# Attention queries and strided keys transposed by VectorE and ScalarE instead of TensorE

## The edit

The transposes of queries (all three groups) and of keys (the two strided groups) leave TensorE. VectorE turns the 32x32 blocks of z into zT, and ScalarE moves the blocks to their place in qT and kT with 16 copies of 32x256. qT and kT of the strided groups are now in the order of positions, and the score matmuls read every fourth column. The strided scores are worked in the block behind the values' block, two chunks in, and the value products in the next group's first block, three chunks in. The keys of the last group are transposed as before.

```diff
-        qTr, kTr = (m.rearrange("p m (r i) -> p m r i", r=RES) for m in (qT, kT))
+        qTr, kTr = (m.rearrange("p m (i r) -> p m r i", r=RES) for m in (qT, kT))
...
+        zT = [arena[:, 3072 + w * 1024:3072 + (w + 1) * 1024] for w in range(2)]
...
                     n0 = N_LOOP + g * 4
-                    chunks(n0, q0, 1, 0, CH)
-                    chunks(n0 + 1, q0 + 1, 0, 0, 5)
-                    head_transposes(0)
-                    chunks(n0 + 1, q0 + 1, 0, 5, CH)
+                    if g == 0:
+                        chunks(n0, q0, 1, 0, CH)
+                    else:
+                        chunks(n0, q0, 1, 0, 3)
+                        comp_values(comp - 1)
+                        chunks(n0, q0, 1, 3, CH)
+                    chunks(n0 + 1, q0 + 1, 0, 0, CH)
+                    if g < NCOMP:
+                        chunks(n0 + 2, q0 + 2, 1, 0, CH)
+                        chunks(n0 + 3, q0 + 3, 0, 0, 2)
+                        comp_scores()
+                        chunks(n0 + 3, q0 + 3, 0, 2, CH)
+                        continue
                     chunks(n0 + 2, q0 + 2, 1, 0, 5)
-                    head_transposes(1)
+                    key_transposes()
                     chunks(n0 + 2, q0 + 2, 1, 5, 7)
-                    if g < NCOMP:
-                        comp_scores()
-                        chunks(n0 + 2, q0 + 2, 1, 7, 8)
-                        chunks(n0 + 3, q0 + 3, 0, 0, 3)
-                        chunks(n0 + 3, q0 + 3, 0, 3, 7)
-                        comp_values()
-                        chunks(n0 + 3, q0 + 3, 0, 7, 8)
-                        continue
...
+                    def moved(which, first, last):
+
+                        act.wait_ge(turned, l * (2 * GROUPS - 1) + g * 2 + which + 1)
+                        for i in range(first, last):
+                            u, f = i // 4, i % 4
+                            mv_ = A((qT, kT)[which][f * 32:(f + 1) * 32].rearrange("p m (t u s) -> p u t m s", t=TT, u=4)[:, u],
+                                    zT[which][u * 32:(u + 1) * 32].rearrange("p (t m f s) -> p f t m s", t=TT, m=PAIRS, f=4)[:, f],
+                                    ACT.Copy)
+                        if last == 16:
+                            mv_.then_inc(qkT_act, 1)
...
                     take(n0 + 1, 1, z[:, 0, 0, :])
                     split(n0 + 1, 4, 8)
-                    transposed(0, qT, qTr)
-                    split(n0 + 2, 0, 4)
+                    for i in range(4):
+                        split(n0 + 2, i, i + 1)
+                        moved(0, 4 * i, 4 * i + 4)
                     take(n0 + 2, 0, z[:, 1, 0, :])
                     split(n0 + 2, 4, 8)
-                    transposed(1, kT, kTr)
+                    if g < NCOMP:
+                        split(n0 + 3, 0, 1)
+                        moved(1, 0, 8)
+                        split(n0 + 3, 1, 2)
+                        moved(1, 8, 16)
+                        split(n0 + 3, 2, 3)
+                        take(n0 + 3, 1, vS[:, 0])
+                        split(n0 + 3, 3, 6)
+                        comp_exponentials()
+                        split(n0 + 3, 6, 7)
+                        for i in range(4):
+                            split(*((n0 + 3, 7, 8) if i == 0 else (n0 + 4, i - 1, i)))
+                            comp_probs_moved(4 * i, 4 * i + 4)
+                        split(n0 + 4, 3, 4)
+                        continue
+                    keys_copied()
...
+                    def turn(which):
+
+                        dve.wait_ge(roped, qk + which + 1)
+                        V.transpose(zT[which], z[:, which].rearrange("p t c -> p (t c)")).then_inc(turned, 1)
...
-                    transposed(0, qT, qTr)
+                    turn(0)
                     gate_sums(1)
                     split(n0 + 2, 0, 4)
                     take(n0 + 2, 0, z[:, 1, 1, :])
                     gate_sums(2)
                     split(n0 + 2, 4, 8)
-                    transposed(1, kT, kTr)
+                    if g < NCOMP:
+                        turn(1)
+                        split(n0 + 3, 0, 3)
+                        take(n0 + 3, 1, vS[:, 1])
+                        split(n0 + 3, 3, 5)
+                        comp_maxima()
+                        split(n0 + 3, 5, 7)
+                        comp_probs_turned()
+                        split(n0 + 3, 7, 8)
+                        comp_sums()
+                        split(n0 + 4, 0, 4)
+                        continue
+                    keys_copied()
```

More of the change, by code:

```diff
@@ L213, in hybrid_layers @@
         own_dve, own_pool, own_act = sem("own_dve"), sem("own_pool"), sem("own_act")
-        mask_set, roped = sem("mask_set"), sem("roped")
+        mask_set, roped, turned = sem("mask_set"), sem("roped"), sem("turned")
         qk_ps, qkT_act, qkT_dve = sem("qk_ps"), sem("qkT_act"), sem("qkT_dve")
@@ L468, in _, with key_transposes @@
                     qk = l * (GROUPS * 2) + g * 2
[L470 to L479, removed]
+                    def key_transposes():
+                        pe.wait_ge(roped, qk + 2)
+                        pe.wait_ge(comp_og_act, comp)
+                        pe.wait_ge(comp_og_dve, comp)
                         for m in range(PAIRS):
@@ L482, in head_transposes @@
                                 at = ((m % 2) * TT + t) * P
-                                tr = pe.transpose(ps[4 + 2 * which + m // 2][:, at:at + P],
-                                                  z[:, which, t, m * P:(m + 1) * P], ident[:])
+                                tr = pe.transpose(ps[6 + m // 2][:, at:at + P], z[:, 1, t, m * P:(m + 1) * P], ident[:])
                         tr.then_inc(qk_ps, 1)
@@ L490, in scores @@
                             pe.wait_ge(qkT_act, qk + 2)
-                            pe.wait_ge(qkT_dve, qk + 2)
+                            pe.wait_ge(qkT_dve, l + 1)
                         else:
@@ L540, in comp_scores, with comp_values @@
                         mm.then_inc(comp_scored, 1)
-                    def comp_values():
+                    def comp_values(comp):
+                        if comp == l * NCOMP:
+                            pe.wait_ge(og_act, l * PAIRS + 1)
+                            pe.wait_ge(og_dve, l * PAIRS + 1)
+                        else:
+                            pe.wait_ge(comp_og_act, comp)
+                            pe.wait_ge(comp_og_dve, comp)
                         pe.wait_ge(vp_landed, (comp + 1) * 2 * 16)
@@ L781, in take, with keys_copied @@
                         A(dst, src, ACT.Copy).then_inc(z_act, 1)
[L783 to L793, removed]
+                    def moved(which, first, last):
[7 more added lines that the diff above has]
+                            mv_.then_inc(qkT_act, 1)
+                    def keys_copied():
+                        act.wait_ge(qk_ps, l + 1)
+                        A(kT[:, 0:2, :], ps[6][:].rearrange("p (m t) -> p m t", m=2), ACT.Copy).then_inc(qkT_act, 1)
                     def comp_exponentials():
@@ L808, in comp_probs_moved, with comp_output_copy @@
                             e.then_inc(comp_pT_act, 1)
-                    def comp_output_copy():
+                    def comp_output_copy(comp):
                         act.wait_ge(comp_pv, comp + 1)
@@ L835, in _ @@
                     take(n0, 0, store[:, g, 0, :])
-                    split(n0, 4, 8)
+                    if g == 0:
+                        split(n0, 4, 8)
+                    else:
+                        split(n0, 4, 7)
+                        comp_output_copy(comp - 1)
+                        act.wait_ge(mdiff_done, l * GROUPS + g)
+                        A(factor[:], mdiff[:], ACT.Exp, scale=SCALE).then_inc(factor_done, 1)
+                        split(n0, 7, 8)
                     split(n0 + 1, 0, 4)
@@ L839, in _ @@
                     split(n0 + 1, 4, 8)
-                    transposed(0, qT, qTr)
-                    split(n0 + 2, 0, 4)
+                    for i in range(4):
+                        split(n0 + 2, i, i + 1)
+                        moved(0, 4 * i, 4 * i + 4)
                     take(n0 + 2, 0, z[:, 1, 0, :])
                     split(n0 + 2, 4, 8)
-                    transposed(1, kT, kTr)
-                    split(n0 + 3, 0, 3)
[L846 to L858, removed]
+                    if g < NCOMP:
[14 more added lines that the diff above has]
+                    keys_copied()
+                    split(n0 + 3, 0, 3)
                     exponentials(0)
@@ L1112, in _, with keys_copied @@
                     qk = l * (GROUPS * 2) + g * 2
[L1114 to L1124, removed]
+                    def turn(which):
+                        dve.wait_ge(roped, qk + which + 1)
+                        V.transpose(zT[which], z[:, which].rearrange("p t c -> p (t c)")).then_inc(turned, 1)
+                    def keys_copied():
```

(2 more changed lines are left out.)

## What the kernel has to compute

```python
(aq, ak, av, ag, su, sv, sg, mq, mk, mv, mo, mg, mi, mf) = split_columns(x @ w_in)
aq = apply_partial_rope(aq.reshape(B, S, nh, 64), cos, sin)
ak = apply_partial_rope(ak.reshape(B, S, nh, 64), cos, sin)
for gi, (window, dilation) in enumerate(((128, 1), (512, 4), (2048, 16))):
    hs = slice(gi * 8, (gi + 1) * 8)
    # query t attends to t, t-d, ..., t-window; softmax(q k^T / 8) v, and the log of its denominator
    o, lse = dilated_window_attention(aq[:, :, hs], ak[:, :, hs], av[:, :, hs], window, dilation)
wts = softmax(stack(lses), axis=0)
att = einsum('gbsh,gbshc->bshc', wts, stack(outs))
...
mix = concatenate([att * silu(ag), sgu * silu(sg), ml * silu(mg)], axis=-1)
x = layer_norm(alpha * x + mix @ w_out)
```

## Baseline

| | before |
|---|---|
| median of 3 runs | 1288.14 us (1287.68 to 1288.28) |
| profiled execution | 1287.82 us |
| its span | 1286.1 us |
| TensorE matmul busy | 1273.0 us (99%) |
| TensorE weight load busy | 1051.0 us (82%) |
| VectorE busy | 880.3 us (68%) |
| ScalarE busy | 633.2 us (49%) |
| GpSimd busy | 241.6 us (19%) |
| granted TensorE clock | 0.997 of full speed |
| chain that ended last | PE 98%, DVE 1%, ACT 1% |
| projection matmuls in the chain (L369) | 91% |

### Its profile

The page is one execution under the profiler, slowest core; times in us unless marked ns, Lnnn a source line. Parts: engine busy times, 40 slices in busy tenths (PEclk is TensorE's granted clock), DMA queues, the critical chain, the costliest instruction groups (busy, mean ns, idle before and its releaser), DMA issues.

```text
span 1286.1 us, 16439 instructions
## 1 busy us (share of the span) xinstructions
PE 1273.0 (99%) x6454; PEld 1051.0 (82%) x6454; DVE 880.3 (68%) x1228; ACT 633.2 (49%) x815; POOL 241.6 (19%) x268
## 2 busy tenths in 40 slices
PE   9999999999999999999999999999999999999996
PEld 8888888877888888888888888888778888888885
DVE  5686786775767665865785867777656676567656
ACT  5446446445555544544563464454455655444441
POOL 1222324320420000400003341342121200004000
PEclk9999999999999999999999999999999999999998
DMA  9866768764565565465657577688546656555662
GB/s 329 293 222 221 252 198 261 264 196 137 177 210 180 169 207 183 135 240 194 211 176 247 184 247 252 202 264 272 166 148 207 189 164 198 178 181 193 196 212 86
DMA packets 129261, 264.98 MB, mean 206 GB/s; under 512 B 8808, under 2 KB 8960, under 8 KB 128672
## 3 DMA queue, kind: packets, MB, share of 16 engines
q1 hardware_dynamic: 123840, 247.49, 60.0%
q0 software_dynamic: 3680, 13.28, 2.9%
q10 hardware_dynamic: 1664, 3.16, 0.7%
HBM read 258.61 MB, written 5.28 MB: 205 GB/s over the span
## 4 chain that ended last, share of the span: by engine, by line
PE 98%; DVE 1%; ACT 1%; issue 0%; DVEq 0%; POOL 0%; POOLq 0%; ACTq 0%
PE ps L369 91%; PE ps L483 1%; PE ps L661 1%; PE ps L387 1%; PE ps L629 1%; PE ps L344 0%; PE ps L524 0%; DVE w_lo L1031 0%; PE ps L538 0%; PE ps L551 0%; ACT w_hi L727 0%; PE ps L509 0%; PE ps L644 0%; PE ps L400 0%; PE ps L680 0%; PE ps L682 0%
## 5 line engine op out<-in xcount | busy, mean ns | idle before, releaser
L1031 DVE TENSOR_TENSOR w_lo<-w_raw,w_hi 128x1024 fp32r<-128x1024 f32 x408 | 531.4, 1320 | 334.5 <-ACT w_hi L727 332.1
L727 ACT ACTIVATE w_hi<-w_raw 128x1024 fp32r<-128x1024 f32 x408 | 428.6, 1058 | 454.2 <-PE ps L369 397.3
L369 PE MATMUL ps<-w_hi,xT_hi 128*128 128x512 f32 x1632 | 644.5, 395 | 0.0
L369 PE MATMUL ps<-w_hi,xT_lo 128*128 128x512 f32 x1632 | 636.2, 390 | 0.0
L369 PE MATMUL ps<-w_lo,xT_hi 128*128 128x512 f32 x1632 | 635.3, 389 | 0.0
L369 PEld LDWEIGHTS ps<-w_hi,xT_hi 128*128 128x128 f32 x1632 | 306.5, 188 | 65.4 <-issue 3.0
L369 PEld LDWEIGHTS ps<-w_hi,xT_lo 128*128 128x128 f32 x1632 | 306.3, 188 | 64.7
L369 PEld LDWEIGHTS ps<-w_lo,xT_hi 128*128 128x128 f32 x1632 | 306.7, 188 | 61.4
L288 POOL TENSOR_TENSOR carried<-ident 1x1 f32<-1x1 f32 x30 | 21.5, 717 | 448.0 <-DVE arena L1354 178.7
L1198 DVE CUSTOM_DVE_ANT_0 mix<-xres,mix 128x1024 f32<-128x1024 f32 x64 | 79.8, 1247 | 1.1
L369 PE MATMUL ps<-ahead,xT_hi 128*128 128x512 f32 x184 | 57.1, 392 | 0.0
(11 more groups left out here) (233 smaller groups left out, 785.5 us busy)
## 6 DMA issues: line engine op xcount, KB each, us to landing
w_raw<-w_in_dram SPq DMA_DIRECT2D x368, 512.0 KB, 4.4
w_raw<-w_out_dram SPq DMA_DIRECT2D x64, 512.0 KB, 4.8
mix<-gate_w_dram SPq DMA_DIRECT2D x32, 512.0 KB, 5.8
mix<-x_t_dram SPq DMA_DIRECT2D x8, 256.0 KB, 6.1
xres<-x_dram ACTq DMA_DIRECT2D x4, 512.0 KB, 10.1
v_dram<-arena POOLq DMA_DIRECT2D x4, 512.0 KB, 5.6
z<-v_dram POOLq DMA_DIRECT2D x8, 256.0 KB, 4.7
z<-ln_g_dram POOLq DMA_DIRECT2D x2, 1024.0 KB, 7.5
```

Source lines behind the costliest of these rows:

```text
L369: mm = pe.matmul(ps[2 * s + t][:], a[:, order[c] * KC + k, t * P:(t + 1) * P], b[:, k], start=(c + k + i == 0), stop=(c == CH - 1 and k == ...
L727: A(hi_of(n, c), w_raw[:, c % RING], ACT.Copy).then_inc(w_hi_done, 1)
L1031: TTn(lo_of(n, c), w_raw[:, c % RING], hi_of(n, c).bitcast(F32), ALU.subtract).then_inc(w_lo_done, 1)
```

## A guess before measuring

The prediction took TensorE, busy for 99% of the span, to bound the kernel. Its terms were 1288.1 - 8.7 (transposes) + 0.5 (strided reads and small waits) = about 1280; predicted 1280.0 us, between 1277.5 and 1285.5.

## Timing with the edit

Change in run time: +0.58%.

The changed kernel takes 1294.4 us (median of 7 runs, 1292.84 to 1300.01) against 1287.92 us before (7 runs, 1287.34 to 1288.28): a ratio of 1.0058, 95% interval 1.0049 to 1.0068. It is 0.6% slower. The profiled execution took 1296.41 us; its span is 1294.7 us, 8.6 us more than before.

A forecast was written before the change was run, and what follows sets the result against it.

The forecast's parts named there:

- The saving: On TensorE, ten batches of eight 128x128 transposes leave its queue, 0.87 us each by the chain's gap: 8.7 us saved.
- The step that failed: Later value products and later merge on GpSimd have about a block of room; no new TensorE wait of size expected.
- The margin: Key moves make ScalarE some 4 us late; four buffers leave 5 us or more between a rounding and its use.
- The strided operands: Score matmuls read queries and keys at stride four; gap 1.10 us per group, if doubled 4.4 us for four groups.
- an allowance of 0.5 us: Added to the forecast time for strided score reads and small waits together: 0.5 us in all.
- The rival that was named: Key moves and turns delay roundings beyond four buffers; TensorE stalls 3 us at ten places, 1309 us; slower by over 0.2%: 0.05.

## Afterwards

### Why the prediction was wrong

The forecast was 1280.0 us, 8.7 us saved and next to nothing lost. The main cause of the 1294.4 us that were measured is a collision off TensorE. The change moved the value products of each strided group on by four chunks of weights, into the next block, and with them GpSimd's merge of the group's attention output, which now ran beside VectorE's gate sums. These stretched from 1.2 us to as much as 3.4 us, the low halves of the weights (w_lo), which VectorE rounds behind them, came 2.05 us late, and TensorE stood still in four places. With the merge's wide products left out the kernel took 1284.07 us, 10.3 us less, with those four waits gone. Next in size is the stride with which TensorE now reads queries and keys, 4.1 us; a fifth wait of TensorE, of 1.32 us, has another cause than the merge.

- The saving was sized right. It was taken as 0.87 us for each of ten transpose batches, from the gap in TensorE's chain. With the merge's products left out and the scores' operands contiguous, the kernel took 1280.27 us, 7.4 us under the 1287.66 us of before, with one wait worth 1.5 us still in it.
- The step that failed is "The later value products and the later merge on GpSimd have about a block of room. I expect no new TensorE wait of size." It asked only when the results of the merge were needed, not what ran on VectorE at the time to which it moved. In the profile before, the merge ran beside four roundings, which took 7.0 us where 4.7 us is usual, and did no harm; the gate sums came after it at 1.2 us each. These two rows show both that the two engines slow each other and how near the gate sums were.
- The Trainium skill, "SBUF — State Buffer", section "Who interferes with whom", says that a VectorE instruction with two inputs in this memory and a GpSimd instruction that reads it contend for a shared pair of ports under an exclusive lock, so that the later one stands still rather than runs slower. The trace agrees: the 3.41 us gate sum ended 1.1 us after the 2.39 us GpSimd sum beside it, and a gate sum alone takes 1.2 us.
- The margin was mis-sized too. The prediction held that "four buffers leave 5 us or more between a rounding and its use". It did not count the four gate sums that stand between two roundings. With the merge's products left out, the low half for the next block was done at 140.9 us in a trace that runs 0.3 us ahead; in the kernel after, with the same work before it, it was done at 145.3 us, some 4 us later, and TensorE had been ready at 143.2 us. So the room was about 2 us, and the stretched operations used twice that.
- In the second layer's first group no margin was left before the change: TensorE began the block there at 710.64 us, 0.1 us behind its pitch of 0.23 us, when the rounding that had begun at 709.27 us was done. A turn of 1.24 us in place of copies of 0.75 us, and a TensorE that came 0.87 us sooner because it no longer transposed there, add up with this to the 1.5 us that the wait cost (1.32 us as the profile counts it, 1.5 us with the time from matmul to matmul). It stands at 1.31 us in every run with the merge or the stride changed; that the turn and the lost batch made it is read from the traces and was not tried alone.

```profile
710.64 0.47 PE L369 MATMUL ps<-w_hi,xT_hi 128*128 128x512 f32 x1
```

- The strided operands were priced right as a possibility (4.4 us if doubled) and wrong as the likely case (within an allowance of 0.5 us). With nothing but contiguous reads put back, the batch of 64 score matmuls went from 2.12 to 1.09 us, and the kernel from 1294.4 to 1291.75 us. Four batches make 4.1 us.
- The Trainium skill, "SBUF — State Buffer", section "Door 1: The DMA port swizzle", has a note on 16-byte lines of this memory, by which full bandwidth needs at least two accesses in a line, and which puts the stride that is still free at 4 float32. Queries and keys at every fourth float32 have one access in each line. With the first the trace agrees: 301 ns a matmul against 221 ns, and twice the time for a batch. If the second is meant to take in a stride of exactly four, the measurement differs, and it decides. Other strides were not tried, so that the lines are the reason is not shown here.
- The rival that was named had key moves and turns, queued ahead of roundings, delay these at all ten places, 3 us each. The moves on ScalarE took 66.4 us in all and stand in no chain of a TensorE wait. A turn on VectorE stands in one of the five, the 1.32 us wait in the second layer's first group.
- Not foreseen at all was what a wait brings with it. Behind two of the four waits of 2.05 us in the profiled execution the granted clock was half for about 3.4 us, some 1.6 us lost each time. The spread of the seven executions fits this, from 1292.84 us at a mean clock of 0.997 to 1300.01 us at 0.993, but only one of them, of 1296.41 us, has a trace.

### What to carry to other kernels

When work is moved in time on an engine that is off the path, look at what will run beside it on the engine that shares its ports, not only at when its result is due: here a merge whose result had about a block of room cost 10 us. Read the room of a ring from its tightest place, where long operations stand between two roundings, and remember that work taken from the bounding engine takes room from all that feed it. A layout that spares a copy but makes TensorE read with a stride can have its price on TensorE; here one line put back told it, 1.0 us a batch.

### What the runs showed of the hardware

A wait of 2.05 us after long full activity was at times followed by a TensorE at half clock (1.2 GHz) for about 3.4 us: after the waits at 145.40 and 240.06 us in one execution, and not after those at 787.51 and 880.53 us. With the first merge delayed it was those at 236.93 and 875.90 us. With contiguous operands there were two such stretches again, behind the waits at 143.86 and 782.26 us. That makes six of the ten waits of 2.05 us in these three profiles. The wait of 1.32 us, in all five profiles of changed kernels, was never followed by it, nor were the two of 0.54 us. Small waits can thus be dearer than they look, and less regular: the seven runs of the kernel after spread by 7.2 us, where the thirteen of before lie within 1.6 us. With contiguous operands and the same four waits, though, seven runs lay within 1.3 us.
